# The first shift block of the adaLN modulation: from dot products on VectorE to f32 products with two columns on TensorE

## The chip, the cores and the metric

One Trainium2 chip, all 8 cores. Each core runs the same program on its own part of the batch, with no exchange between them. The metric is device time in microseconds (us) of the slowest core. Engines: PE is TensorE (PEld its weight loads), DVE is VectorE, ACT is ScalarE, POOL is GpSimd, SP is SyncE, which here only issues DMAs.

## The reference, cut to what matters

```
def ada_mod(cvec, w, b):
    m = silu(cvec) @ w + b                     # w_ada is 1024 x 9216
    return m.reshape(9, 1024)                  # nine blocks: shift, scale, gate for each of three norms

def modulate(x, g, shift, scale):
    return rmsnorm(x, g) * (1 + scale) + shift

x += 0.5 * gate1 * swiglu_1(modulate(x, g1, shift1, scale1))      # FFN 1
h  = modulate(x, g2, shift2, scale2)                              # mixer: projections, two attentions, output
x += 0.5 * gate3 * swiglu_2(modulate(x, g3, shift3, scale3))      # FFN 2
y  = rmsnorm(x, g_final)
```

There are two conditioning vectors on a core: c_ctx for its 1024 context tokens and one row of c for its 4096 latent tokens. Every modulation block is therefore needed twice. The code numbers the blocks m = 0 to 8; m = 0 is the shift of the first norm, m = 1 its scale, m = 2 its gate.

## The kernel before, in words

The whole program is one list of items that `sequence()` (line 90) writes out. Each engine's program walks through that list in order and issues what concerns it, so the list fixes the order of work on every engine and on both DMA-issuing queues. `Plan` (line 563) counts the semaphores through the list, and assigns PSUM banks (line 603) and the ring slots of the weights and of the modulation weights (lines 682 and 713). Tokens are handled in tiles of 512, features on partitions: P0 and P1 are context tiles, S0 to S7 latent tiles. FFN 1 runs over 22 hidden blocks j; for each, G and U are 8 matmuls of 128x128 weights with 512 bf16 columns (L913), ACT takes the tanh (L1117), DVE makes the product (L1293, L1300).

**The start**, where the change lies, is in the list: load tile P0; the 8 items `("ada", 1, c)` with `("adaf", 1)` behind the last; the squares of P0 summed on PE by f32 products with a matrix of ones (L951) and its 1/rms on ACT (L1102, L1104); the 8 items `("ada", 0, c)`, with the load of tile P1 behind the second, and `("adaf", 0)` behind the last; the eight `mod`/`modh` pairs of P0 (DVE L1283, ACT L1111); then G and U of P0 for j = 0 to 4, with the norm of P1 among them (squares L1093, sum L1272 and L1276 on DVE, L955 on PE); then G and U of P1 for j = 0 to 4, and then both tiles by turns.

**One ada item (before)**: 128 of the block's 1024 outputs. Its weights are 128 rows (one output each, on partitions) of 1024 f32, a DMA of 512 KB from `w_ada` into one of six slots WA. DVE multiplies them with silu(c), broadcast over the partitions, and sums along the row (L1250), once for each conditioning vector; each of the two adds 1 to the semaphore `dot`. The `adaf` item adds the bias for both vectors (L1258); for a scale block it also makes GS (L1263).

**Queues.** SP issues, in the order of the list: the vector c, the biases (L1473), the gains, six ada loads, three small tables, tile P0 (L1496), then each ada load (L1446) behind the item whose slot it takes, waiting on `dot` for that item; the load of P1 stands behind `("ada", 0, 1)` and so behind the loads of `("ada", 0, 6)` and `("ada", 0, 7)`. The first loads of block m = 2 follow, then the stores of the cast FFN weights to DRAM (L1556). POOL issues the casting loads of the FFN weights (f32 in DRAM to bf16 in the six slots WR, L1581): each reads 1 MB and writes 512 KB. The first six wait at L1577 for `dot` of `("ada", 0, 1)`. The two queues appear in the trace as q1 (hardware, SP) and q0 (software, POOL).

Of the kernel before, what the change touches and what calls it, by code (L numbers as in the profile page):

```python
# [414 lines left out]
def signals(it, rt=None):  # L415
    k = it[0]
    if k == "init":
        return {"ini": 3, "si": 1}
    if k == "lam":
        return {"lam": 5, "le": 1}  # L420
    if k == "ada":
        return {"dot": 2}
# [140 lines left out]
class Plan:  # L563
# [39 lines left out]
    def banks(self):  # L603
        ring = collections.deque([6, 7, 0, 1, 2, 3])
        self.bank = {}
        self.bank_free = {}
        owner = {}
        held = {}
# [73 lines left out]
    def ring(self, kinds, n):  # L682
# [28 lines left out]
        return loads, after, start  # L711

    def ada(self):
        free = [(-1, s) for s in range(6)]
        val = collections.Counter()
        self.wa = {}
        self.wa_after = collections.defaultdict(list)
        cut = self.pos["ldx", "S0"]
        items = [i for i, it in enumerate(self.seq) if it[0] == "ada"]
        for n, i in enumerate(items):  # L720
            if i > cut:
                free = [f for f in free if f[1] >= 4]
            free.sort()
            r, s = free.pop(0)
            assert r < i
            val[s] += 16
            it = self.seq[i]
            self.wa[it] = (s, val[s], self.at["dot", self.seq[r]] if r >= 0 else 0)
            e = r
            if n >= 16:  # L730
                e = max(r, items[n - 3])
            self.wa_after[e].append(it)
            free.append((i, s))
# [14 lines left out]
def build_nc():  # L748
# [6 lines left out]
    def din(name, shape, dt=F32):  # L755
        return nc.dram_tensor(name, list(shape), dt, kind="ExternalInput").ap()
# [8 lines left out]
    xs = din("xs", [8, 128, 8, ST])  # L765
    cvec = din("cvec", [1, 2 * D])
    w_ada = din("w_ada", [72, 128, D])
    b_ada = din("b_ada", [128, 72])
# [60 lines left out]
    LJ = sb("LJ", [128, 2, 64])  # L829
    SM = sb("SM", [128, 8])  # L830
    RG = sb("RG", [128, 24064], BF16)

# [35 lines left out]

    names = sorted(plan.total) + ["ini%d" % i for i in range(6)] + ["wl%d" % i for i in range(NW)] + ["dl%d" % i for i in range(ND)]
    names += ["wlc%d" % i for i in range(NW)] + ["dlc%d" % i for i in range(ND)]  # L870
# [37 lines left out]
    def tensor_program(e):  # L908
# [8 lines left out]
        for i, it in enumerate(seq):  # L917
# [21 lines left out]
            elif k == "O":  # L939
# [5 lines left out]
                else:  # L945
                    pe.wait_ge("ot", ot_done(TILES[t].src))
                proj(PSB[plan.bank[it]], wview(ld.slot), f % 2, TILES[t].ot, "o", it[3], it[4])
            elif k == "sq" and on_pe(it):
                pe.wait_ge("ini", 3)
# [39 lines left out]
            elif k == "PQ":  # L989
# [3 lines left out]
                for s, v in plan.bank_free[it]:  # L993
                    pe.wait_ge(s, v)
                pe.wait_ge("dot", 144)
                pe.wait_ge("kd", max(at["kd", x] for x in (("K", p, kc) if kc < 4 else ("Ks", p), ("Q", p, qc) if qc < 4 else ("Qs", p, qc))))
# [74 lines left out]
    def scalar_program(e):  # L1071
        act = Lane(e, S)
        act.wait_ge("ini0", 16)
        CBF = CB.rearrange("p g d -> p (g d)")
        e.activation(CBF, CBF, AF.Silu).then_inc(S["si"], 1)
        for i, it in enumerate(seq):
            k = it[0]
# [75 lines left out]
            elif k == "PQ":  # L1153
                _, p, u, bb = it
                act.wait_ge("pq", at["pq", it])
                act.wait_ge("pvp", b4.get("pvp", 0))
                act.wait_ge("dot", 144)
                e.activation(PTP[bb].rearrange("p (m k n) -> p m k n", m=2, k=2), S4.rearrange("p (m k n) -> p m k n", m=2, k=2),
                             AF.Exp, scale=0.125).then_inc(S["px"], 1)
            elif k == "PV" and len(it) == 3:  # L1160
                act.wait_ge("pvp", at["pvp", it])
                act.wait_ge("ot", b4.get("ot", 0))
                act.wait_ge("dot", 144)
                dst = OE if UNITS[it[2]][0] == "d" else OEP
# [24 lines left out]
    def vector_program(e):  # L1189
# [38 lines left out]
        for i, it in enumerate(seq):  # L1228
            k = it[0]
            b4 = before[i]  # L1230
            if k == "lam":
# [10 lines left out]
                e.tensor_scalar(HGAIN[:, 0:1], HGAIN[:, 0:1], 1.0 - LAM_INIT, None, ALU.mult).then_inc(S["lam"], 1)  # L1242
            elif k == "ada":
                _, m, c = it
# [7 lines left out]
            elif k == "adaf":  # L1252
                m = it[1]
                n = m // 3
                af = b4.get("af", 0)
                dve.wait_ge("dot", b4["dot"])
                for g in range(2):
                    e.tensor_tensor(out=MOD[:, g, 8 * m:8 * m + 8], in0=MOD[:, g, 8 * m:8 * m + 8], in1=BADA[:, 8 * m:8 * m + 8], op=ALU.add).then_inc(S["af"], 1)  # L1258
                if m % 3:
# [178 lines left out]
    def sync_program(e):  # L1438
# [3 lines left out]
        def load_ada(ada):  # L1442
            for it in ada:
                slot, val, free = plan.wa[it]
                sp.wait_ge("dot", free)
                e.dma_start(out=WA[slot], in_=w_ada[8 * it[1] + it[2]]).then_inc(S["wa%d" % slot], 16)  # L1446
# [22 lines left out]
        for i, it in enumerate(seq):  # L1469
            k = it[0]  # L1470
            b4 = before[i]
            if k == "init":
                e.dma_start(out=BADA[:, :], in_=b_ada[:, :]).then_inc(S["ini1"], 16)  # L1473
                e.dma_start(out=GAINS[:, :], in_=gains[:, :]).then_inc(S["ini2"], 16)
                load_ada(plan.wa_after[-1])
# [94 lines left out]
    def gpsimd_program(e):  # L1570
# [3 lines left out]
        def cast_w(loads):  # L1574
            for ld in loads:
                if ld.first:
                    pool.wait_ge("dot", at["dot", ("ada", 0, 1)])  # L1577
                    if ld.free:
                        pool.wait_ge(*ld.free)
                    pool.wait_ge("wb%d" % ld.slot, ld.val - 16)  # L1580
                    e.dma_start(out=WR[:, ld.slot, :], in_=f_w[ld.kind][ld.idx]).then_inc(S["wlc%d" % ld.slot], 16)  # L1581
# [114 lines left out]
def make_in_maps(inp):  # L1696
# [17 lines left out]
    def pc(v):  # L1714
# [4 lines left out]
    blkd[64:, 64:] = 1.0  # L1719
    qn, kn = f(inp["q_norm"][0]), f(inp["k_norm"][0])  # L1720
    shared = {
        "w_ada": np.ascontiguousarray(f(inp["w_ada"][0]).T).reshape(72, 128, D),
        "b_ada": np.ascontiguousarray(pc(f(inp["b_ada"][0]))),
# [13 lines left out]
    for core in range(8):  # L1737
        b, half = core // 2, core % 2
        order = np.concatenate([np.arange((1 - half) * OWN_TOK, (2 - half) * OWN_TOK),
                                np.arange(half * OWN_TOK, (half + 1) * OWN_TOK)])  # L1740
        m = dict(shared)
        m["xp"] = _fm(xp_all[4 * core:4 * core + 4].reshape(PROMPT_TOK, D))
        m["xs"] = _fm(xs_all[b][order])
        m["cvec"] = np.concatenate([f(inp["c_ctx"]), f(inp["c"])[b]]).reshape(1, 2 * D)
        m["cdk"] = np.ascontiguousarray(f(inp["cache_diff_k"][b, 0]).reshape(512, 4, 128).transpose(1, 2, 0))
        m["cgk"] = np.ascontiguousarray(f(inp["cache_gqa_k"][b, 0]).reshape(512, 128).T)
        m["cdv"] = np.ascontiguousarray(f(inp["cache_diff_v"][b, 0]).reshape(4, 128, 4, 128).transpose(2, 1, 0, 3).reshape(4, 128, 512))
        cg = f(inp["cache_gqa_v"][b, 0]).reshape(4, 128, 2, 64).transpose(1, 0, 2, 3)
        cgv = np.ones((128, 4, 3, 64), np.float32)
        cgv[:, :, 0] = cg[:, :, 0]  # L1750
        cgv[:, :, 2] = cg[:, :, 1]
        m["cgv"] = cgv.reshape(128, 768)
        ct = np.tile(C2[order].T, (2, 1)).reshape(128, 8, ST)
        st = np.tile(S2[order].T, (2, 1)).reshape(128, 8, ST)
        m["rope"] = np.ascontiguousarray(np.stack([ct, st], axis=2).transpose(1, 0, 2, 3))
        maps.append(m)
# [19 lines left out]
```

## Time and profile before

| | us |
|---|---|
| median of 3 runs | 3750.22 |
| lowest and highest of the 3 | 3558.37 and 3868.92 |
| the profiled execution's own time | 3554.05 |
| its span, on the slowest core (core 6) | 3552.5 |
| spans of the 8 cores in it | 3527.4 to 3552.5 |

The span runs from the first to the last instruction of a core. Times in the rows are counted from the span's start. "idle before <-releaser" names what ended the wait of an engine. The granted TensorE clock is given as a share of 2.4 GHz.

### The profile page before, as it was taken

To read this page: it belongs to the slowest core of one execution; us is meant where nothing else is said; L and a number is where in the kernel's file an instruction comes from. 1 tells how busy PE (TensorE), PEld (TensorE's weight loads), DVE (VectorE), ACT (ScalarE), POOL (GpSimd) and SP (SyncE) were. 2 spreads that over 40 slices of the span, in tenths; PEclk is the share of its full clock that TensorE was granted. 3 is DMA by queue.
4 is the path that set the end of the run, shared out by engine and by line. 5 is a ranking of instruction groups with operands and counts; after the bars stand their busy time and mean duration, and the time that the engine had idled before them with its cause. 6 is when DMAs were issued, how large, how long until landed. Compare 5 with 4: busy or idle time off the path is not lost.

```text
span 3552.5 us, 49541 instructions; the slowest of 8 cores (3527.4 to 3552.5 us)
## 1 busy us (share of the span) xinstructions
PE 3248.8 (91%) x15458; PEld 1382.6 (39%) x15762; DVE 2435.4 (69%) x2927; ACT 2013.8 (57%) x2520; POOL 80.3 (2%) x137
## 2 busy tenths in 40 slices
PE   3998799899989999998989999999999999999997
PEld 1443344444544444444433333333333333333343
DVE  6566379776367565555667778877887888778743
ACT  3123353454445343533468787787787878788631
POOL 0000100000100000000000000000000000000000
PEclk8999899999999999999999999999999999999999
DMA  8887868647654759675453334333433334233443
GB/s 245 174 214 215 229 210 283 195 148 210 207 161 145 223 185 230 193 223 173 141 172 99 118 101 161 101 116 102 158 109 108 108 100 164 95 114 101 153 151 112
DMA packets 144398, 572.69 MB, mean 161 GB/s; under 512 B 16624, under 2 KB 24304, under 8 KB 139760
## 3 DMA queue, kind: packets, MB, share of 16 engines
q1 hardware_dynamic: 128800, 491.57, 42.1%
q0 software_dynamic: 15344, 77.93, 10.8%
q8 instruction: 136, 2.23, 0.3%
q14 instruction: 118, 0.97, 0.1%
HBM read 542.50 MB, written 90.51 MB: 178 GB/s over the span
## 4 chain that ended last, share of the span: by engine, by line
PE 64%; DVE 12%; issue 9%; DMA 8%; ACT 5%; SPq 0%; DVEq 0%; ACTq 0%; POOL 0%; POOLq 0%
PE PSA L913 29%; PE PSA L936 13%; PE PSA L1060 11%; PE PSA L1041 7%; DVE RG L1436 4%; DMA WR<-s_gu 2%; ACT RG L1176 2%; DMA s_in<-WR 2%; DMA RG<-w_ada 2%; DMA RG<-rope 1%; PE PSA L982 1%; DVE FIN L1421 1%; DVE MT L1283 1%; DVE PSA L1250 1%; PE PSA L955 1%
## 5 line engine op out<-in xcount | busy, mean ns | idle before, releaser
L913 PE MATMUL PSA<-HB,WR 128*128 128x512 bf16 x6637 | 1568.0, 384 | 118.2 <-DMA WR<-s_gu 42.1
L1176 ACT ACTIVATE RG<-PSA 128x1024 bf16<-128x1024 f32 x1152 | 1114.1, 1022 | 289.6 <-PE PSA L1041 227.3
L913 PEld LDWEIGHTS PSA<-HB,WR 128*128 128x128 bf16 x6800 | 663.5, 99 | 960.2 <-issue 220.2
L1436 DVE TENSOR_TENSOR RG<-RG 128x2048 f32<-128x2048 f32 x272 | 622.0, 2287 | 11.7 <-DVE RG L1436 0.5
L936 PE MATMUL PSA<-HID,DR 128*128 128x512 bf16 x2588 | 599.1, 380 | 8.1 <-DMA DR<-w_dn 2.6
L1060 PE MATMUL PSA<-RG 128*128 128x512 bf16 x2218 | 589.3, 384 | 12.8 <-issue 7.1
L1293 DVE SCALAR_TENSOR_TENSOR TH<-TH,PSA 128x512 f32<-128x512 f32 x352 | 240.2, 682 | 334.9 <-ACT TH L1117 334.2
L1041 PE MATMUL PSA<-QTS,RG 64*128 64x512 bf16 x2304 | 382.2, 384 | 53.0 <-ACT RG L1176 48.2
L936 PEld LDWEIGHTS PSA<-HID,DR 128*128 128x128 bf16 x2640 | 257.5, 98 | 326.9 <-issue 28.4
L1117 ACT ACTIVATE TH<-PSA 128x512 f32<-128x512 f32 x352 | 208.3, 596 | 301.6 <-PE PSA L913 293.4
L1060 PEld LDWEIGHTS PSA<-RG 128*128 128x128 bf16 x2304 | 181.2, 98 | 310.7 <-issue 170.9
L1300 DVE TENSOR_TENSOR HID<-TH,PSA 128x512 bf16<-128x512 f32 x330 | 226.4, 686 | 84.2 <-PE PSA L913 52.0
L1093 ACT ACTIVATE SQ<-XB 128x512 f32<-128x512 f32 x240 | 144.1, 626 | 234.1 <-DVE XB L1311 148.6
L1111 ACT ACTIVATE HB<-MT,MOD 128x512 bf16<-128x512 f32 x208 | 144.2, 721 | 202.6 <-DVE MT L1283 202.1
L1041 PEld LDWEIGHTS PSA<-QTS,RG 64*128 64x128 bf16 x2304 | 111.1, 93 | 368.7 <-issue 348.6
L1311 DVE SCALAR_TENSOR_TENSOR XB<-PSA,GT,XB 128x512 f32<-128x512 f32 x168 | 124.9, 747 | 143.4 <-PE PSA L936 131.0
L1276 DVE TENSOR_TENSOR NS<-NS,SQ 128x512 f32<-128x512 f32 x186 | 128.2, 689 | 77.7 <-ACT SQ L1093 71.5
L1124 ACT ACTIVATE RG<-PSA 128x512 f32<-128x512 f32 x98 | 58.2, 595 | 206.8 <-PE PSA L913 198.5
L1283 DVE SCALAR_TENSOR_TENSOR MT<-XB,GS,RSTD 128x512 f32<-128x512 f32 x192 | 136.6, 746 | 10.6 <-ACT HB L1111 6.9
L1250 DVE SCALAR_TENSOR_TENSOR JUNK<-RG,FIN 128x1024 bf16<-128x1024 f32 x72 | 87.7, 1218 | 39.2 <-DMA RG<-w_ada 39.1
L1117 ACT ACT_TABLE_LOAD x61 | 78.3, 1283 | 32.8 <-PE PSA L913 31.6
L1338 DVE COPY FIN<-PSA 128x1024 f32<-128x1024 f32 x32 | 39.1, 1222 | 72.5 <-PE PSA L1060 72.4
(122 smaller groups left out, 1803.2 us busy)
## 6 DMA issues: line engine op xcount, KB each, us to landing
WR<-s_gu SPq DMA_DIRECT2D x308, 512.0 KB, 4.3
DR<-s_dn SPq DMA_DIRECT2D x112, 704.0 KB, 4.2
RG<-w_ada SPq DMA_DIRECT2D x72, 512.0 KB, 5.9
RG<-s_kt SPq DMA_DIRECT2D x96, 384.0 KB, 3.7
WR<-s_in SPq DMA_DIRECT2D x65, 512.0 KB, 6.4
RG<-s_vg SPq DMA_DIRECT2D x48, 576.0 KB, 3.8
RG<-s_vd SPq DMA_DIRECT2D x48, 384.0 KB, 3.1
XB<-xs SPq DMA_DIRECT2D x7, 2048.0 KB, 13.5
```

Of the source, the lines that this page charges most:

```text
L913: ins = e.matmul(dst, W[:, kc, half * 128:half * 128 + 128], HB[:, h, kc, :], start=(kc == 0), stop=(kc == 7))
L936: ins = e.matmul(PSB[plan.bank[it]], DR[:, ld.slot, j * 128:(j + 1) * 128], hid[:, j, :], start=(j == 0), stop=(j == NJ - 1))
L1041: ins = e.matmul(PSB[2 * h + m], KKT[third % 2][64 * m:64 * m + 64, kk * 128:(kk + 1) * 128], QTS[64 * m:64 * m + 64, c, :], start=True, s ...
L1060: ins = e.matmul(PSB[4 + m], v, PT[s % NPT][:, 1024 * h + 512 * m:1024 * h + 512 * m + 512], start=(step == 0 and h == 0), stop=(step == S ...
L1093: e.activation(SQ[:, c % 2, :], XT[TILES[t].x][:, c, :], AF.Square).then_inc(S["sq"], 1)
L1111: e.activation(HB[:, hslot(t, n), c, :], MT[:, b4.get("h", 0) % 2, :], AF.Identity, bias=MOD[:, group(t), 24 * n + c:24 * n + c + 1]).then ...
L1117: e.activation(TH[:, n % NTH, :], PSB[plan.bank[it]], AF.Tanh, scale=0.5).then_inc(S["th"], 1)
L1176: e.activation(PT[s % NPT][:, 1024 * h:1024 * h + 1024], PSA[:, 2 * h:2 * h + 2, :].rearrange("p b n -> p (b n)"), AF.Exp, scale=0.125).th ...
L1283: e.scalar_tensor_tensor(out=MT[:, w % 2, :], in0=XT[TILES[t].x][:, c, :], scalar=GS[:, group(t), 8 * n + c:8 * n + c + 1], in1=RSTD[:, :] ...
L1293: e.scalar_tensor_tensor(out=TH[:, n % NTH, :], in0=TH[:, n % NTH, :], scalar=1.0, in1=PSB[plan.bank[it]], op0=ALU.add, op1=ALU.mult).then ...
L1300: e.tensor_tensor(out=HIDS[TILES[it[1]].hid][:, it[2], :], in0=TH[:, n % NTH, :], in1=PSB[plan.bank[it]], op=ALU.mult).then_inc(S["hid"], 1)
L1436: e.tensor_tensor(out=ACC, in0=ACC, in1=PT[s % NPT], op=ALU.add).then_inc(S["ac"], 1)
```

## The change

The block m = 0 is computed on PE. Its weights are laid out by the host with the contraction on partitions: for each c, the slot holds eight 128x128 f32 matrices. A new input `cvt` (128 x 16) holds both conditioning vectors on partitions, ACT applies Silu to it as well (a second wait and activation behind the first). Each item `("ada", 0, c)` becomes 8 f32 matmuls of a 128x128 weight matrix with 2 columns into PSUM bank 3, counted by a new semaphore `dp`. The waits of the slots' next loads go by `dp` where the freed slot held a block-0 item. DVE no longer handles these items; `("adaf", 0)` waits for `dp` = 8 and reads the sums out of PSUM. POOL's first casting loads wait for `dot` of `("ada", 1, 6)` in place of `("ada", 0, 1)`. Where the code waited for all 144 counts of `dot` it now waits for the total, 128. The other eight blocks stay as they are.

```diff
@@ def signals
     if k == "init":
-        return {"ini": 3, "si": 1}
+        return {"ini": 3, "si": 2}
...
+    if k == "ada" and it[1] == 0:
+        return {"dp": 1}
@@ Plan.banks
-        owner = {}
+        owner = {3: ("af", self.at["af", ("adaf", 0)])}
@@ Plan.ada
+    def ada_done(self, it):
+        name = "dp" if it[1] == 0 else "dot"
+        return name, self.at[name, it]
...
-            self.wa[it] = (s, val[s], self.at["dot", self.seq[r]] if r >= 0 else 0)
+            self.wa[it] = (s, val[s], self.ada_done(self.seq[r]) if r >= 0 else None)
@@ tensor_program
+            elif k == "ada" and it[1] == 0:
+                slot, val, _free = plan.wa[it]
+                pe.wait_ge("wa%d" % slot, val)
+                pe.wait_ge("si", 2)
+                for kc in range(8):
+                    ins = e.matmul(PSB[3][:, 2 * it[2]:2 * it[2] + 2], WA[slot][:, 128 * kc:128 * kc + 128], CT[:, 2 * kc:2 * kc + 2], start=(kc == 0), stop=(kc == 7))
+                ins.then_inc(S["dp"], 1)
@@ scalar_program
+        act.wait_ge("ini6", 16)
+        e.activation(CT[:, :], CT[:, :], AF.Silu).then_inc(S["si"], 1)
@@ vector_program
-            elif k == "ada":
+            elif k == "ada" and it[1]:
...
-                dve.wait_ge("dot", b4["dot"])
+                if m:
+                    dve.wait_ge("dot", b4["dot"])
+                    dots = [MOD[:, g, 8 * m:8 * m + 8] for g in range(2)]
+                else:
+                    dve.wait_ge("dp", 8)
+                    dots = [PSB[3][:, 0:16].rearrange("p (c g) -> p g c", g=2)[:, g, :] for g in range(2)]
@@ sync_program
-                sp.wait_ge("dot", free)
+                if free:
+                    sp.wait_ge(*free)
...
                 e.dma_start(out=BADA[:, :], in_=b_ada[:, :]).then_inc(S["ini1"], 16)
+                e.dma_start(out=CT[:, :], in_=cvt[:, :]).then_inc(S["ini6"], 16)
@@ gpsimd_program
-                    pool.wait_ge("dot", at["dot", ("ada", 0, 1)])
+                    pool.wait_ge("dot", at["dot", ("ada", 1, 6)])
@@ make_in_maps
+    w_ada = np.array(f(inp["w_ada"][0]).T).reshape(72, 128, D)
+    w_ada[0:8] = w_ada[0:8].reshape(8, 128, 8, 128).transpose(0, 3, 2, 1).reshape(8, 128, D)
```

## Rows read from the trace of the kernel before

**Rows 1.** The page, part 1: busy time and share of each engine
```profile
PE 3248.8 (91%) x15458; PEld 1382.6 (39%) x15762; DVE 2435.4 (69%) x2927; ACT 2013.8 (57%) x2520; POOL 80.3 (2%) x137
```

**Rows 2.** The chain that ended last, 0 to 95 us: start, length, what
```profile
12.13 16.61 DMA RG<-w_ada
...
60.44 3.58 PE PSA L913 x8
```

**Rows 3.** The timeline of DVE at the start: start, length, instructions [idle before]
```profile
28.90 1.23 DVE L1250 SCALAR_TENSOR_TENSOR JUNK<-RG,FIN 128x1024 bf16<-128x1024 f32 x1 [5.13 <-DMA RG<-w_ada]
...
34.09 0.24 DVE L1263 SCALAR_TENSOR_TENSOR GS<-MOD,GAINS 128x8 f32<-128x8 f32 x2
34.25 1.22 DVE L1250 SCALAR_TENSOR_TENSOR JUNK<-RG,FIN 128x1024 bf16<-128x1024 f32 x1
...
52.83 0.24 DVE L1258 TENSOR_TENSOR MOD<-MOD,BADA 128x8 f32<-128x8 f32 x2
53.05 1.41 DVE L1283 SCALAR_TENSOR_TENSOR MT<-XB,GS,RSTD 128x512 f32<-128x512 f32 x2
```

**Rows 4.** The timeline of PE, 0 to 110 us
```profile
28.16 10.62 PE L951 MATMUL PSA<-SQ,ONESF 128*128 128x512 f32 x16 [28.16 <-ACT SQ L1093]
60.44 9.28 PE L913 MATMUL PSA<-HB,WR 128*128 128x512 bf16 x32 [21.65 <-ACT HB L1111]
...
90.39 19.80 PE L913 MATMUL PSA<-HB,WR 128*128 128x512 bf16 x89 [2.68 <-ACT HB L1111]
```

**Rows 5.** The timeline of ACT, 0 to 110 us
```profile
40.94 0.63 ACT L1104 ACTIVATE RSTD<-RSTD 128x512 f32<-128x512 f32 x1
...
65.87 1.14 ACT L1093 ACTIVATE SQ<-XB 128x512 f32<-128x512 f32 x2
```

**Rows 6.** The timeline of the issuing queues SP and POOL
```profile
1.51 0.42 SPq L1473 DMA_DIRECT2D BADA<-b_ada  x1
...
31.41 0.33 SPq L1446 DMA_DIRECT2D RG<-w_ada  x1
...
39.04 0.33 SPq L1446 DMA_DIRECT2D RG<-w_ada  x1
39.42 0.42 SPq L1496 DMA_DIRECT2D XB<-xp  x1
39.62 3.38 POOL L1581 DMA_DIRECT2D WR<-w_gu  x6 [38.92 <-DVE PSA L1250]
```

**Rows 7.** Groups by line and shape, PEld and PE: count | busy us, mean ns
```profile
L951 PEld LDWEIGHTS PSA<-SQ,ONESF 128*128 128x128 f32 x16 | 3.7, 253 | 34.3 <-issue 34.2
...
L970 PE MATMUL PSA<-WR,HB 128*128 128x128 bf16 x320 | 19.5, 219 | 0.0
...
L951 PE MATMUL PSA<-SQ,ONESF 128*128 128x512 f32 x16 | 10.6, 811 | 28.2 <-ACT SQ L1093 28.2
```

**Rows 8.** The timeline of PEld at 28 and at 37 us
```profile
28.13 0.50 PEld L951 LDWEIGHTS PSA<-SQ,ONESF 128*128 128x128 f32 x2 [28.13 <-issue]
...
37.66 0.30 PEld L951 LDWEIGHTS PSA<-SQ,ONESF 128*128 128x128 f32 x2 [0.81 <-issue]
```

**Rows 9.** A window of 5 us: engines' busy time, PEclk, DMA share, GB/s
```profile
45.00:50.00 5.00, 0.00 (x0) 0.00 (x0) 5.00 (x9) 0.00 (x0) 0.00 (x0) 0.50 0.99 237
```

**Rows 10.** DMA queues in 30:38, 43:45 and 60:65 us: packets, MB, share of 16 engines
```profile
q1 hardware_dynamic: 771, 2.79, 100.1%
...
q0 software_dynamic: 2, 0.01, 3.6%
...
q0 software_dynamic: 153, 0.56, 67.6%
q1 hardware_dynamic: 155, 0.57, 32.2%
```

**Rows 11.** DMA issues of those at 31.41, 39.04 and 39.42: us to landing last
```profile
RG<-w_ada SPq DMA_DIRECT2D x1, 512.0 KB, 6.6
...
RG<-w_ada SPq DMA_DIRECT2D x1, 512.0 KB, 5.9
...
XB<-xp SPq DMA_DIRECT2D x1, 2048.0 KB, 15.8
```

More of the change, by code:

```diff
@@ L766, in build_nc @@
     cvec = din("cvec", [1, 2 * D])
+    cvt = din("cvt", [128, 16])
     w_ada = din("w_ada", [72, 128, D])
@@ L830, in build_nc @@
     SM = sb("SM", [128, 8])
+    CT = sb("CT", [128, 16])
     RG = sb("RG", [128, 24064], BF16)
@@ L867, in build_nc @@
     S4 = PSA[:, 4:6, :].rearrange("p b n -> p (b n)")
-    names = sorted(plan.total) + ["ini%d" % i for i in range(6)] + ["wl%d" % i for i in range(NW)] + ["dl%d" % i for i in range(ND)]
+    names = sorted(plan.total) + ["ini%d" % i for i in range(7)] + ["wl%d" % i for i in range(NW)] + ["dl%d" % i for i in range(ND)]
     names += ["wlc%d" % i for i in range(NW)] + ["dlc%d" % i for i in range(ND)]
@@ L994, in tensor_program @@
                     pe.wait_ge(s, v)
-                pe.wait_ge("dot", 144)
+                pe.wait_ge("dot", plan.total["dot"])
                 pe.wait_ge("kd", max(at["kd", x] for x in (("K", p, kc) if kc < 4 else ("Ks", p), ("Q", p, qc) if qc < 4 else ("Qs", p, qc))))
@@ L1156, in scalar_program @@
                 act.wait_ge("pvp", b4.get("pvp", 0))
-                act.wait_ge("dot", 144)
+                act.wait_ge("dot", plan.total["dot"])
                 e.activation(PTP[bb].rearrange("p (m k n) -> p m k n", m=2, k=2), S4.rearrange("p (m k n) -> p m k n", m=2, k=2),
@@ L1162, in scalar_program @@
                 act.wait_ge("ot", b4.get("ot", 0))
-                act.wait_ge("dot", 144)
+                act.wait_ge("dot", plan.total["dot"])
                 dst = OE if UNITS[it[2]][0] == "d" else OEP
@@ L1255, in vector_program @@
                 af = b4.get("af", 0)
-                dve.wait_ge("dot", b4["dot"])
+                if m:
[4 more added lines that the diff above has]
+                    dots = [PSB[3][:, 0:16].rearrange("p (c g) -> p g c", g=2)[:, g, :] for g in range(2)]
                 for g in range(2):
-                    e.tensor_tensor(out=MOD[:, g, 8 * m:8 * m + 8], in0=MOD[:, g, 8 * m:8 * m + 8], in1=BADA[:, 8 * m:8 * m + 8], op=ALU.add).then_inc(S["af"], 1)
+                    e.tensor_tensor(out=MOD[:, g, 8 * m:8 * m + 8], in0=dots[g], in1=BADA[:, 8 * m:8 * m + 8], op=ALU.add).then_inc(S["af"], 1)
                 if m % 3:
@@ L1720, in make_in_maps @@
     qn, kn = f(inp["q_norm"][0]), f(inp["k_norm"][0])
+    w_ada = np.array(f(inp["w_ada"][0]).T).reshape(72, 128, D)
+    w_ada[0:8] = w_ada[0:8].reshape(8, 128, 8, 128).transpose(0, 3, 2, 1).reshape(8, 128, D)
     shared = {
-        "w_ada": np.ascontiguousarray(f(inp["w_ada"][0]).T).reshape(72, 128, D),
+        "w_ada": w_ada,
         "b_ada": np.ascontiguousarray(pc(f(inp["b_ada"][0]))),
@@ L1744, in make_in_maps @@
         m["cvec"] = np.concatenate([f(inp["c_ctx"]), f(inp["c"])[b]]).reshape(1, 2 * D)
+        m["cvt"] = np.ascontiguousarray(m["cvec"].reshape(2, 8, 128).transpose(2, 1, 0).reshape(128, 16))
         m["cdk"] = np.ascontiguousarray(f(inp["cache_diff_k"][b, 0]).reshape(512, 4, 128).transpose(1, 2, 0))
```

## The prediction

> **What bounds the kernel now.** I read the page first. PE is busy for 91% of the span [rows 1], so in the steady stages the time is PE's, and an edit to DVE work can pay only where PE stands still. The edit touches the first 60 us, so next comes the chain that ended last in that stretch: it runs through a wait for a DMA of modulation weights (12.13 to 28.74 us) and reaches PE's first FFN matmul at 60.44 us [rows 2]. What happens between is read off the timelines. DVE resumes at 28.90 us with the last two scale items, has GS at 34.1 to 34.3 us, then works on block 0 from 34.25 us up to its bias add at 52.83 us; the first `mod` of P0 follows at 53.05 us [rows 3]. PE sums the squares of P0 from 28.16 to 38.78 us, then idles 21.65 us for HB, starts G of P0 at 60.44 us, and is dense from 90.39 us on [rows 4]. 1/rms of P0 is ready at 40.94 + 0.63 = 41.57 us [rows 5]. So block 0 on DVE is what ends last before P0's modulation: 11.5 us later than 1/rms. From the bias add to the first G are 60.44 - 52.83 = 7.61 us, and from there to dense PE 29.95 us, a chain of DVE and ACT steps on P1 that the change leaves alone. Whatever moves the bias add of block 0 moves the dense part by as much, and nothing behind it has a start of its own in time: casting loads and ada loads wait for slots that PE and DVE free.
>
> **Removed.** 8 items, about 18.5 us of DVE (34.25 to 52.83 us) [rows 3]. If the shift were free, the first `mod` could follow 1/rms, 11.5 us earlier (11.1 with the 0.4 us below). That is the ceiling.
>
> **Added ahead of everything.** One more small DMA on SP before the ada loads: 0.42 us as that of the biases [rows 6]. It may vanish behind the transfers; I count +0.4 us from here on. Silu on 16 columns on ACT lies in the time in which ACT waits for tile P0; at most 0.63 us by a 512-column activation [rows 5], hidden. The bias add reading PSUM: two instructions of 0.12 us as now [rows 3], up to 0.2 us more.
>
> **Added on PE, the main term.** PE takes its queue in order, and block 0 stands behind the squares. So it can't begin before 38.78 + 0.4 = 39.2 us, though the weights of four items have long landed. Each f32 product is two weight loads and two matmuls in the trace: the 8 square products give 16 of each [rows 4, 7]. 64 products are 128 passes of a 128x128 f32 load and a 2-column matmul. No row has such a pass. Bounds: below, the 0.061 us (19.5 us over 320) between bf16 matmuls of 128 columns, each with its own load [rows 7]; above, 10.62 / 16 = 0.66 us, a pass with 512 f32 columns [rows 4]. The nearest rows are the f32 loads themselves, as 2 columns leave the matmul next to nothing: two loads take 0.30 us together at 37.66 us, and 0.50 us at 28.13 us, PE's first [rows 8], so 0.15 us a pass on a warm array, 0.25 us on a cold one; the mean duration of such a load is 0.253 us [rows 7].
>
> Which clock holds? PE has two levels here, and at 45 to 50 us, some microseconds after the squares, the granted clock reads 0.50, that is 1.2 GHz [rows 9]. In the changed kernel PE isn't idle there, but its columns are so few that I expect the clock to fall all the same after the first two blocks. The sum: 39.2 + 2 x 16 x 0.15 = 44.0 us; six blocks cold, 6 x 16 x 0.25 = 24.0, give 68.0 us. DVE, idle since 34.7 us, adds the bias at 68.2 us; first G at 68.2 + 7.6 = 75.8 us, against 60.44: **+15.4 us**. In general the delay is 128 x pass - 13.4 us; it breaks even at 0.105 us a pass.
>
> The Trainium skill (TensorE: Matmul & The Clock Gate, "LDWEIGHTS (loading the stationary operand)") puts a load at its columns over 1.2, in ns: an estimate of 107 ns for 128 columns. By it alone the 128 passes would be 13.7 us, almost exactly the break-even, and the delay about nothing. The loads above measure longer [rows 7, 8], and I go by them.
>
> **The DMA queues.** The first six casting loads go from the dot of `(0, 1)` to that of `(1, 6)`, which is also what released SP's load at 31.41 us [rows 6]. POOL's first issue stood 0.7 us behind its release [rows 6], so now 32.5 us in place of 39.62. Between 43 and 45 us the cast queue had moved 2 packets [rows 10]: it flows 5.4 us after the first issue, so from about 37.9 us. That is ahead of some ada loads of block 0. What sharing costs is in the packet counts: alone, SP's queue moved 771 packets in 8 us; with the cast queue active both move the same number, 155 and 153 in 5 us [rows 10]. A 512 KB ada load (128 rows, about 144 packets) thus needs 1.5 us alone and 4.65 us beside casts. `(0, 4)`, issued at 31.41, landed at 38.0 us [rows 6, 11] and is just through; `(0, 5)` then lands at 42.9, `(0, 6)` at 47.5, `(0, 7)` at 52.2 us, against 39.04 + 5.9 = 44.9 us before [rows 6, 11]. The loads of `(0, 6)` and `(0, 7)` now wait for PE's first and second block, 41.6 and 44.0 us, instead of DVE's (39.04 us for the second); both are in the queue before their turn. PE needs `(0, 7)` at 64.0 us, so all this is hidden, with 12 us to spare. If the passes ran at 0.107 us or less, the cover would be gone and the landing would bind. Behind it in SP's queue is tile P1: issued at 44.5 us instead of 39.42 [rows 6]. Behind `(0, 7)`, and with a duration of 15.8 us at worst as before [rows 11], it lands by 68 us; ACT needs it at 65.87 + 15.4 = 81 us [rows 5]. Hidden. The FFN weights come earlier than before and PE later: no wait. Bank 3 is free long before the fifth G or U needs it. The other eight blocks, their slots and waits move with the rest.
>
> **The sum.** 3554.05 + 15.4 = **3569 us**, against the profiled execution's 3554.05. The median of the three runs shown is 3750.22; they spread by 310 us, the lowest is 3558.37. My forecast is one of the same kind of execution as the profiled one; a change of +0.4% holds against any of them. Under 2%, some 71 us, a measurement of this kernel can hardly tell a difference from none.
>
> **The rivals.**
> - *The array stays at 2.4 GHz.* Loads count as work and the clock holds: 39.2 + 128 x 0.15 = 58.4 us, G at 66.2 us, +5.8: **3560 us**. For it: PE has an instruction running all the time. Against: two columns of 512 are next to no multiplying.
> - *The delay is taken up later.* PE waits for 9% of the span [rows 1]; if a transfer that doesn't move with the start ends one of those waits, the 15 us are absorbed: **3554 us**. Against: loads wait for slots.
> - *Not slower: short passes.* At the lower bound of 0.061 us a pass, PE would be through at 47.0 us but for the load of `(0, 7)`: issued after two blocks, 41.2 us, it lands 5.9 us later at best [rows 11], 47.1 us; its block to 48.1 us; G at 55.9 us, -4.5: **3549.5 us**. With the load at 52.2 us instead it is +0.6. This case needs both less than 0.105 us a pass and no sharing with the casts. The intended 11 us are out of reach by PE's order alone.
> - *Slower by over 2%: f32 passes cost what they cost for 512 columns.* One mechanism: a fixed time of the f32 mode. At 0.66 us, 84.5 us on PE: +71 us; at the mean matmul of 0.811 us [rows 7] +90: **3644 us**. It decides from 0.66 us a pass. Against it: bf16 matmuls of 128 columns follow each other in 0.061 us, so time goes with columns.
>
> **How the numbers follow.** Forecast 0.50, clock stays up 0.27, absorbed 0.10, not slower 0.08, f32 passes long 0.05. The range: below, 3549.5 less the 4 us by which the lowest timed run and the profiled one differ, 3545 us. Above, load and matmul may overlap badly: 0.25 + 0.219 us (the mean 128-column matmul [rows 7]) would be +47 us; I go halfway between that and the forecast, with the run's spread, to 3595 us. Left out: the long passes, and the rest of the bad overlap. All cases but one, and the whole range, lie within 2%: faster 0.01, same 0.94, slower 0.05. No case reaches faster by 2%: even the ceiling is 11 us, 0.3%.
>
> **What would show it.** PE: 128 f32 loads from about 39 us, right behind the squares, the first blocks in 2.4 us each and later ones in 4 us, with PEclk falling to 0.50 by 50 us; the last at about 68 us. DVE: idle from 34.7 to 68 us, bias add there. `(0, 7)` landed by 52 us, and no wait of PE for w_ada. First G near 76 us, dense PE near 106 us. POOL's first cast at 32.5 us. I am wrong if the first G comes at or before 60 us, if a block waits for its weights, if the clock stays at 1.00, or if the shift at 90 us isn't there at the end of the span.

## The result, and the profile after

| | before | after |
|---|---|---|
| median of 23 executions each, us | 3565.8 (3554.3 to 4010.8) | 3596.9 (3562.8 to 3977.8) |
| ratio of the undisturbed ones | | 1.0031 [1.0017, 1.0046] |
| profiled execution, its span | 3554.05 | 3571.99, 3570.5 (core 5) |
| first G, mean of the 8 cores | 59.7 | 68.8 |

The change makes the kernel slower by 0.31% [0.17%, 0.46%], 11 us of 3560 (6 to 16): well inside 2%, and still more than nothing. In some executions all cores of a die run at a lower granted clock, whatever the kernel; these lift the two medians over all executions by different amounts, so the ratio leaves them out.

The page's first part, beside [rows 1]:

```profile
PE 3310.0 (93%) x15890; PEld 1411.9 (40%) x15890; DVE 2418.0 (68%) x2895; ACT 2014.1 (56%) x2521; POOL 80.1 (2%) x137
```

DVE has lost 17.4 us, the 18.5 us that were removed as near as two executions agree. PE has 61.2 us more, of which the new products are 25; before lacks some records of its matmuls (15458 beside 15762 loads), after has as many of the one as of the other. So totals don't tell what the change costs, and the start has to be read. The chain that ended last (start, length, what), beside [rows 2]:

```profile
28.52 7.49 PE PSA L966 x10
...
39.09 24.98 PE PSA L961 x128
64.38 0.76 DVE MT L1305
...
71.76 3.59 PE PSA L921 x8
```

Before, the chain reached the first FFN matmul through DVE's dots; this piece of it stands just ahead of the first `mod`:

```profile
51.52 1.21 DVE PSA L1250 x2
```

Now it runs through the 128 passes on PE (L961). The timelines of PE, DVE, the issuing queues and ACT, beside [rows 3 to 6]:

```profile
28.52 10.57 PE L966 MATMUL PSA<-SQ,ONESF 128*128 128x512 f32 x16 [28.52 <-ACT SQ L1110]
38.92 25.12 PE L961 MATMUL PSA<-CT,RG 128*128 128x2 f32 x128
71.76 8.87 PE L921 MATMUL PSA<-HB,WR 128*128 128x512 bf16 x32 [7.71 <-ACT HB L1128]
...
101.33 13.97 PE L921 MATMUL PSA<-HB,WR 128*128 128x512 bf16 x64 [2.90 <-ACT HB L1128]
```

```profile
34.26 0.24 DVE L1285 SCALAR_TENSOR_TENSOR GS<-MOD,GAINS 128x8 f32<-128x8 f32 x2
64.16 0.24 DVE L1280 TENSOR_TENSOR MOD<-PSA,BADA 128x8 f32<-128x8 f32 x2 [29.65 <-PE PSA L961]
64.38 1.42 DVE L1305 SCALAR_TENSOR_TENSOR MT<-XB,GS,RSTD 128x512 f32<-128x512 f32 x2
```

```profile
31.59 12.38 SPq L1469 DMA_DIRECT2D RG<-w_ada  x4
44.02 0.62 SPq L1520 DMA_DIRECT2D XB<-xp  x1
```

```profile
32.17 3.38 POOL L1605 DMA_DIRECT2D WR<-w_gu  x6 [31.47 <-DVE PSA L1267]
```

```profile
77.20 1.14 ACT L1110 ACTIVATE SQ<-XB 128x512 f32<-128x512 f32 x2
```

DVE has GS at 34.26 us as before and then waits 29.65 us for PE. Block 0, which ended at 52.83 us on DVE, ends at 64.16 us. The first G follows 7.6 us behind the bias add and the third group of them, from which PE is dense, 29.6 us behind the first: 7.61 and 29.95 us before. So nothing but the end of block 0 moved the start: +11.3 us on core 5 against the core of [rows 4], +9.1 us in the mean of the cores (68.8 against 59.7 us).

The granted clock is in the windows of L961's instructions (stretch, us; PE busy (x), PEld busy (x), PEclk, DMA share, GB/s), beside [rows 9]:

```profile
39.00:40.00 1.00, 1.00 (x11) 1.00 (x10) 1.00 0.95 188
40.00:41.00 1.00, 1.00 (x11) 1.00 (x11) 1.00 0.84 209
41.00:42.00 1.00, 1.00 (x8) 1.00 (x8) 0.66 1.09 209
42.00:43.00 1.00, 1.00 (x6) 1.00 (x6) 0.50 1.02 201
...
50.00:60.00 10.00, 10.00 (x48) 10.00 (x48) 0.50 1.05 269
```

A count in brackets is of the records that touch the window, and the records of passes overlap, so 11 in a microsecond are some 9 passes. A pass (one f32 load of 128 columns, one matmul of 2) takes 0.11 us at 2.4 GHz: SP's issue at 40.84 us, released by the 16th, stands 1.9 us behind the first pass, and in e2 below 40 of them take 4.52 us. At 1.2 GHz it takes 0.21 us (48 in 10 us). PE counts as busy all the time, and the clock falls all the same, between 41 and 42 us. By 43 us every pass costs about twice what the first did. On the eight cores the fall stands 2.4 to 5.3 us behind the first pass.

The transfers, DMA queues in 36:38, 40:42 and 42:44 us (packets, MB, share of 16 engines) and the issues at 40.84 and 43.64 us and of tile P1 (last number: us to landing), beside [rows 10, 11]:

```profile
q0 software_dynamic: 74, 0.30, 95.2%
q1 hardware_dynamic: 30, 0.08, 11.2%
...
q0 software_dynamic: 56, 0.19, 57.9%
q1 hardware_dynamic: 56, 0.23, 38.6%
...
q0 software_dynamic: 80, 0.32, 93.0%
q1 hardware_dynamic: 38, 0.09, 16.6%
...
RG<-w_ada SPq DMA_DIRECT2D x1, 512.0 KB, 10.0
...
RG<-w_ada SPq DMA_DIRECT2D x1, 512.0 KB, 12.2
...
XB<-xp SPq DMA_DIRECT2D x1, 2048.0 KB, 21.8
```

The casting loads flow already at 36 us, 4 us after their first issue. From 38 to 42 us both queues move about the same number of packets, as in [rows 10], but from 42 to 44 us the casting queue moves 80 and SP's 38: the packets are not shared equally all the time. The load of `(0, 7)`, which took 5.9 us, now takes 12.2 us, and that of `(0, 6)` 10.0 us. `(0, 7)` lands at 43.64 + 12.2 = 55.8 us; PE wants it about 60.6 us, 16 passes before its end, and P1 lands at 65.8 us, wanted at 77.20. PE has no wait for modulation weights on its list: all this is hidden, behind passes at half clock.

### The profile page after: what moved, and what is told of

Read it like the earlier page. It is cut to its first block, busy times and chain, and to the rows that moved or that the text cites. A ratio compares the mean times of both kernels' runs of the same rounds, so it can differ in the third digit from the quotient of the medians.

```text
span 3570.5 us, 50060 instructions; the slowest of 8 cores (3542.6 to 3570.5 us)
## 1 busy us (share of the span) xinstructions
PE 3310.0 (93%) x15890; PEld 1411.9 (40%) x15890; DVE 2418.0 (68%) x2895; ACT 2014.1 (56%) x2521; POOL 80.1 (2%) x137
## 4 chain that ended last, share of the span: by engine, by line
PE 66%; DVE 11%; issue 8%; DMA 8%; ACT 5%; SPq 1%; DVEq 0%; ACTq 0%; POOL 0%; POOLq 0%
PE PSA L921 30%; PE PSA L944 12%; PE PSA L1075 11%; PE PSA L1056 7%; DVE RG L1458 4%; ACT RG L1193 2%; DMA WR<-s_gu 2%; DMA s_in<-WR 2%; DMA RG<-w_ada 1%; PE PSA L997 1%; DMA RG<-rope 1%; DVE PSA L1267 1%; DVE FIN L1443 1%; DVE MT L1305 1%; PE PSA L1081 1%
## 5 line engine op out<-in xcount | busy, mean ns | idle before, releaser
L921 PE MATMUL PSA<-HB,WR 128*128 128x512 bf16 x6800 | 1589.4, 385 | 92.1 <-DMA WR<-s_gu 36.4
L944 PE MATMUL PSA<-HID,DR 128*128 128x512 bf16 x2640 | 609.9, 383 | 12.3 <-DMA DR<-w_dn 7.5
L1075 PE MATMUL PSA<-RG 128*128 128x512 bf16 x2304 | 601.7, 384 | 3.8 <-DVE FIN L1360 3.6
L1322 DVE TENSOR_TENSOR HID<-TH,PSA 128x512 bf16<-128x512 f32 x330 | 226.5, 686 | 85.8 <-PE PSA L921 55.4
L1267 DVE SCALAR_TENSOR_TENSOR JUNK<-RG,FIN 128x1024 bf16<-128x1024 f32 x64 | 78.0, 1219 | 34.9 <-DMA RG<-w_ada 25.9
```

Of the source, the lines that this page charges most:

```text
L921: ins = e.matmul(dst, W[:, kc, half * 128:half * 128 + 128], HB[:, h, kc, :], start=(kc == 0), stop=(kc == 7))
L944: ins = e.matmul(PSB[plan.bank[it]], DR[:, ld.slot, j * 128:(j + 1) * 128], hid[:, j, :], start=(j == 0), stop=(j == NJ - 1))
L1075: ins = e.matmul(PSB[4 + m], v, PT[s % NPT][:, 1024 * h + 512 * m:1024 * h + 512 * m + 512], start=(step == 0 and h == 0), stop=(step == S ...
L1322: e.tensor_tensor(out=HIDS[TILES[it[1]].hid][:, it[2], :], in0=TH[:, n % NTH, :], in1=PSB[plan.bank[it]], op=ALU.mult).then_inc(S["hid"], 1)
```

## The experiments

My theory when they began: the 0.21 us pass sets the end of block 0, since PE's clock has fallen, and the clock fell for want of columns; the sharing of the DMA queues is hidden, but only as long as the passes are slow. The rivals: the loads of `w_ada` set the end of block 0 and the passes hide behind them; the delay is lost or taken up elsewhere on the way; a pass costs 0.2 us whatever the clock does.

In the table the first G is the mean of the 8 cores' first bf16 matmul of 512 columns in each profiled execution. It moves by up to a microsecond between executions of one kernel (68.8 and 69.3 us for after, 57.8 and 56.9 us for the split of e8 and e10), where the time moves by several, so it carries most of the verdicts. For before it stands on one profiled execution.

| run | first G, us | time |
|---|---|---|
| before | 59.7 | |
| after | 68.8 | 1.0031 [1.0017, 1.0046] |
| e1_casts_late | 68.5 | one execution, 3582.3 |
| e2_half_passes | 64.7 | one execution, 3568.9 |
| e3_half_late | 55.4 | one execution, 3552.7 |
| e4_double_passes | 95.5 | four executions, 3592.8 to 4016.3; the lowest beside 3560.5 |
| e5_cols128 | 64.4 | two executions, 3584.1 and 3668.4 |
| e6_cols128_late | 59.0 | 1.0003 [0.9968, 1.0038] |
| e7_split5_3 | 57.9 | 0.9983 [0.9951, 1.0015] |
| e8_split4_4_cols128 | 57.8 | 0.9966 [0.9933, 0.9999] |
| e9_split4_4_late | 55.8 | six executions, the two lowest 3565.0 and 3566.9 beside about 3568 |
| e10_split4_4_again | 56.9 | 0.9989 [0.9978, 1.0001] |
| e11_after_again | 69.3 | 1.0033 [1.0011, 1.0055] |

**Do the transfers or the passes bound block 0?** First only the release of the casting loads is moved, to PE's second block, so that they start at 38.3 to 44.3 us.

```
-                    pool.wait_ge("dot", at["dot", ("ada", 1, 6)])
+                    pool.wait_ge("dp", 2)
```

> The changed kernel, with POOL's first casting loads released by PE's second block (dp 2, about 43.5 us) in place of the dot of (1, 6) (31.5 us). My theory: PE's passes set the end of block 0 and the sharing of the DMA queues is hidden, so the loads of block 0 land some 6 to 9 us earlier, the 128 passes still end 25 us after they begin, and the first G stays at 25.1 + 7.7 us behind the first pass (71.8 us on core 5). The rival, that the casts' place in the queue is what delays the start: the first G comes at least 4 us earlier.

The loads of `(0, 6)` and `(0, 7)` landed 3.4 to 7.5 us after their issue over the cores, instead of 10.0 to 15.4, and the start did not move (68.5 against 68.8 us). Timeline of PE, core 0 of e1:

```profile
39.46 22.79 PE L961 MATMUL PSA<-CT,RG 128*128 128x2 f32 x128
69.96 9.61 PE L921 MATMUL PSA<-HB,WR 128*128 128x512 bf16 x32 [7.71 <-ACT HB L1128]
```

So in the changed kernel the sharing costs nothing, as forecast. Then half of block 0's passes, which leaves half of the contraction of the first shift out; once with the casting loads where the change has them, once with them late.

```
-                for kc in range(8):
-                    ins = e.matmul(..., start=(kc == 0), stop=(kc == 7))
+                for kc in range(4):
+                    ins = e.matmul(..., start=(kc == 0), stop=(kc == 3))
```

> Half of the contraction of block 0 is left out (4 products per item instead of 8, 64 passes), so the shift of the first norm is a partial sum. My theory: on passes alone PE would end some 10 to 11 us after its first one, at about 50 us; but then the cover of the DMA queues is gone, since the load of (0, 7) lands only at 52 to 56 us, and block 0 ends about 2 us behind that landing: first G at 62 to 66 us, with PE waiting for w_ada. The rival, that DMA never matters here: first G at about 58 us.

> Both edits: half of block 0's contraction left out, and the casts released by PE's second block. My theory: with short passes the casts' place decides, so here (0, 7) lands at about 47 us and the first G at 56 to 59 us, 5 to 8 us ahead of the run with half the passes and early casts. The rival (casts never matter): both at the same time within 1 us.

Timeline of PE, core 0 of e2:

```profile
39.31 4.52 PE L961 MATMUL PSA<-CT,RG 128*128 128x2 f32 x40
45.34 1.84 PE L961 MATMUL PSA<-CT,RG 128*128 128x2 f32 x8 [1.51 <-DMA RG<-w_ada]
50.18 1.83 PE L961 MATMUL PSA<-CT,RG 128*128 128x2 f32 x8 [3.00 <-DMA RG<-w_ada]
55.00 1.84 PE L961 MATMUL PSA<-CT,RG 128*128 128x2 f32 x8 [2.98 <-DMA RG<-w_ada]
64.55 9.09 PE L921 MATMUL PSA<-HB,WR 128*128 128x512 bf16 x32 [7.71 <-ACT HB L1128]
```

and core 7 of e3:

```profile
36.73 11.47 PE L961 MATMUL PSA<-CT,RG 128*128 128x2 f32 x64
55.92 8.87 PE L921 MATMUL PSA<-HB,WR 128*128 128x512 bf16 x32 [7.72 <-ACT HB L1128]
```

With half the passes PE waits before each of the last three items, about 4.8 us apart, and the start comes only 4.1 us earlier than after's; the same kernel with the casts late has no such wait and starts 9.3 us earlier still, more than I gave it. The passes of e3 take 9.1 to 11.5 us over the cores in place of 22.5 to 25.1, 13.6 us less in the mean, and 13.4 us arrive at the first G. Both halves of the theory stand: the passes bound the changed kernel, and the shared queue is next, close behind. On five cores of e3 the first G stood 8.3 to 9.2 us behind the last pass instead of 7.7 or 8.1, and it waited for a cast FFN weight there: the third bound, met again below.

**Does the delay reach the end?** Every product of block 0 computed twice, 256 passes.

```
-                for kc in range(8):
+                for kc in range(16):
...
+                    (kc % 8 in place of kc in the operands, start and stop)
```

> Each product of block 0 is made twice (256 passes; the second round restarts the sum, so the result is the same). My theory: 128 more passes at the half clock, 0.21 us each, so the first G moves by 25 to 28 us against the changed kernel, to about 98 us, and all of it reaches the end: the ratio to the kernel before is 1.003 + 27/3560 = 1.0107 (1.009 to 1.012). The rival, that later stretches take a late start up: the ratio stays below 1.006 though the first G moves by 27 us.

Timeline of PE, core 2 of e4:

```profile
40.06 49.84 PE L961 MATMUL PSA<-CT,RG 128*128 128x2 f32 x256
98.00 9.49 PE L921 MATMUL PSA<-HB,WR 128*128 128x512 bf16 x31 [8.10 <-ACT HB L1128]
```

and the window of the same instructions:

```profile
45.00:90.00 45.00, 44.90 (x213) 44.81 (x212) 0.50 0.81 225
```

The clock stays at 0.50 for as long as the stream lasts, 45 us of it. The first G comes 26.7 us after that of the changed kernel, 35.8 us after that of before. Four executions came of it: 3592.8, 3645.6, 3862.0 and 4016.3 us. The lowest, the profiled one, stands 32.3 us above the median of before beside it (3560.5), and the mean span of its eight cores is 31.5 us longer than that of before on the same chip (3578.0 against 3546.5). The next one, 3645.6 us, is 53 us longer still, which nothing at the start explains, so the size rests on one execution. Most of the 35.8 us arrives at the end, far above the rival's ceiling (a ratio of 1.006, 21 us); that a few microseconds are taken up on the way isn't excluded.

**Is it the clock, or the f32 load?** The same 128 passes, with a moving operand of 128 columns in place of 2 (the others hold ones and values of other products, and their sums are never read): 64 times the columns. If a pass is 0.2 us by itself it gets longer; if columns hold the clock, shorter. Once with the casts early, once late.

```
-    CT = sb("CT", [128, 16])
+    CT = FIN[:, 2048:2192]
...
+                pe.wait_ge("ini", 4)
                 for kc in range(8):
-                    ins = e.matmul(PSB[3][:, 2 * it[2]:2 * it[2] + 2], ..., CT[:, 2 * kc:2 * kc + 2], ...)
+                    ins = e.matmul(PSB[3][:, 2 * it[2]:2 * it[2] + 128], ..., CT[:, 2 * kc:2 * kc + 128], ...)
...
+        e.memset(CT[:, 16:144], 1.0).then_inc(S["ini"], 1)
```

> The changed kernel with 128 columns per product instead of 2: the moving operand is widened with ones, each item's first two output columns are the wanted ones and the rest is overwritten or ignored, so the result is the same. My theory: what made the passes long is the half clock, and the clock fell because two columns give the array next to nothing to do. With 128 columns the clock stays at 1.00 and a pass takes 0.11 to 0.13 us though it does 64 times the columns: 128 passes in 14 to 17 us instead of 25. The load of (0, 7) then binds as in the run with half the passes: first G at 62 to 65 us (mean of the cores; the changed kernel 68.8). The rival, that a pass is bound by its load alone and the clock falls all the same: passes of 0.2 us or more and a first G at 69 us or later.

> 128 columns per product, and the casts released by PE's second block (dp 2). My theory: full clock and no queue sharing ahead of the last load, so block 0 ends 14 to 17 us behind the first pass and the first G comes at 58 to 62 us (mean of the cores), as in the kernel before (59.7); ratio 0.999 to 1.001. The rival (clock falls whatever the columns): first G at 68 us or later, ratio 1.003.

Timeline of PE, core 6 of e6:

```profile
37.55 14.45 PE L962 MATMUL PSA<-FIN,RG 128*128 128x128 f32 x128
59.72 8.79 PE L921 MATMUL PSA<-HB,WR 128*128 128x512 bf16 x32 [7.72 <-ACT HB L1129]
```

and its windows (stretch, us; busy time and count of PE, PEld, DVE, ACT, POOL; PEclk, DMA share, GB/s):

```profile
40.00:45.00 5.00, 5.00 (x47) 5.00 (x46) 0.00 (x0) 0.50 (x1) 3.06 (x6) 1.00 0.48 140
45.00:50.00 5.00, 5.00 (x47) 5.00 (x46) 0.00 (x0) 0.00 (x0) 0.31 (x1) 1.00 1.05 297
```

The same windows of the changed kernel:

```profile
40.00:45.00 5.00, 5.00 (x31) 5.00 (x31) 0.00 (x0) 1.77 (x3) 0.00 (x0) 0.63 1.00 189
45.00:50.00 5.00, 5.00 (x25) 5.00 (x25) 0.00 (x0) 0.00 (x0) 0.00 (x0) 0.50 1.01 220
```

Both have PE and PEld busy for the whole 5 us. In the second window the one is granted 1.00 and shows 47 records, the other 0.50 and 25. The 128 passes take 14.45 us on every core of e6 (0.113 us each) against 22.5 to 25.1 us over the cores of the changed kernel. A pass of 2 columns took 0.11 us too while the clock was at 1.00 (above), so the clock is the whole difference. With the clock held, the first G comes at 59.0 us, where before has it (59.7). The ratio, 1.0003 [0.9968, 1.0038], fits that, but its interval also holds the 1.0031 of the changed kernel, so the time alone doesn't tell the two apart. Of the three rivals, the fixed price of an f32 load falls.

With the casts early, e5 gets half of that. Timeline of PE, core 4:

```profile
37.89 10.88 PE L962 MATMUL PSA<-FIN,RG 128*128 128x128 f32 x96
50.49 2.02 PE L962 MATMUL PSA<-FIN,RG 128*128 128x128 f32 x16 [1.72 <-DMA RG<-w_ada]
54.41 2.02 PE L962 MATMUL PSA<-FIN,RG 128*128 128x128 f32 x16 [1.90 <-DMA RG<-w_ada]
```

96 passes at 0.113 us, then PE waits twice for its weights: the first G is at 64.4 us, and 59.0 us in e6. What hid the sharing was the slow clock. On all cores the clock holds at 1.00 through the 96 passes; on two of them it falls to 0.50 behind the first or the second of these waits.

**Can the products help at all?** PE can't begin before the squares are through, and DVE is idle from then on. So the items are split: the first on DVE, the last on PE, and both work at once. Five and three items with 2 columns; four and four with 128; in both the casting loads are released at the dot of `(0, 1)`, in e9 at that of `(0, 3)`.

```
+TE = 5        (4 in e8 and e9)
+def on_te(it):
+    return it[0] == "ada" and it[1] == 0 and it[2] >= TE
...
-            elif k == "ada" and it[1] == 0:
+            elif on_te(it):
...
-                    pool.wait_ge("dot", at["dot", ("ada", 1, 6)])
+                    pool.wait_ge("dot", at["dot", ("ada", 0, 1)])
```

> Block 0 shared out: items 0 to 4 on VectorE as before, items 5 to 7 on TensorE with two columns; the casts released by the dot of (0, 1) as before. My theory: VectorE is through with its items at about 45 us (mean), PE with its three at 45 to 48 us, bound by the landing of (0, 7) at about 44 us plus one block; first G at 54 to 56 us, 4 to 6 us ahead of the kernel before, and the ratio 0.9985 (0.997 to 1.000). The rival, that the start isn't on the path to the end: ratio 1.000 or above though the first G comes 4 us earlier.

> Block 0 shared out four and four, the TensorE items with 128 columns, casts released as in the kernel before. My theory: blocks of 1.8 to 2 us on PE at the full clock, so that the landing of (0, 7) at about 44 us is what ends last; VectorE is through at 43 us; first G at 52.5 to 55 us (mean of the cores), ratio 0.998 (0.9965 to 0.9995). If the clock fell with 128 columns too, first G at 55 us or later.

> As the split four and four with 128 columns, but POOL's first casting loads wait for VectorE's last item of block 0 (dot of (0, 3), about 42.5 us) instead of the dot of (0, 1) (39 us). My theory: the loads of (0, 6) and (0, 7) land before the cast queue flows, so no item of PE waits for weights after 46 us and block 0 ends at about 46 us on all cores; first G then at 54 to 56 us instead of 57.8 (mean of the cores), unless the first cast FFN weights, which landed 15.6 us behind their issue in the kernel before, come later than HB: then the first G stands at 57 to 59 us with HB ready before it. Ratio 0.997 (0.995 to 0.999) either way.

The first two missed: 57.9 and 57.8 us. Timeline of PE, core 2 of e8:

```profile
37.83 5.57 PE L969 MATMUL PSA<-FIN,RG 128*128 128x128 f32 x48
47.54 3.45 PE L969 MATMUL PSA<-FIN,RG 128*128 128x128 f32 x16 [4.14 <-DMA RG<-w_ada]
59.09 9.38 PE L928 MATMUL PSA<-HB,WR 128*128 128x512 bf16 x31 [8.09 <-ACT HB L1136]
```

PE has the first three of its items through by 43.4 us and waits 4.14 us for `(0, 7)`, issued at about 38.6 us and landed 8.8 us later, since it shares with the casts. By then PE has stood still and its 16 passes take 3.45 us, the half-clock price; the granted clock in the windows of the same core:

```profile
46.00:47.00 1.00, 0.00 (x0) 0.00 (x0) 0.00 (x0) 0.00 (x0) 0.00 (x0) 1.00 1.17 283
48.00:50.00 2.00, 2.00 (x11) 2.00 (x11) 0.00 (x0) 0.00 (x0) 0.00 (x0) 0.50 0.99 260
```

So it went on six of the eight cores, with waits of 2.3 to 5.1 us; on cores 0 and 5 the load came in time and the clock held. I had placed the casts by the start of block 0, not by its last load. Released two dots later, core 0 of e9:

```profile
46.05 2.02 PE L969 MATMUL PSA<-FIN,RG 128*128 128x128 f32 x16 [1.37 <-DMA RG<-w_ada]
57.29 9.11 PE L928 MATMUL PSA<-HB,WR 128*128 128x512 bf16 x31 [9.22 <-DMA WR<-w_gu]
```

The wait for `w_ada` is down to 1.37 us, and what ends the wait of the first G is no longer HB but its cast weight: HB was ready some 1.6 us earlier. The start is now between two transfers that want the same time. 55.8 us is what this order gives, 4 us ahead of before, where the ceiling was 11.

**Do the splits beat before?** e8 and the changed kernel once more, side by side on one chip.

> The split four and four with 128 columns again, unchanged, on another chip. Expected: the first G at 56 to 59 us (mean of the cores; 57.8 in its first run, where PE waited for the load of (0, 7)), ratio to the kernel before 0.9985 (0.997 to 1.000), worked out as 2 us less of 3560 at the first G; the 0.9966 of its first run is then mostly chance.

> The changed kernel again, unchanged, beside the two above on the same chip. Expected: passes of 0.2 us at the half clock, first G at 68 to 70 us (mean of the cores), ratio to the kernel before 1.0026 (1.001 to 1.0045), worked out as 9.1 us at the first G.

1.0033 [1.0011, 1.0055] for the changed kernel, 0.9989 [0.9978, 1.0001] for the split. The intervals don't meet, so the split is faster than the change. Against before, e8 gave 0.9966 [0.9933, 0.9999] and 0.9989 [0.9978, 1.0001], with a start 1.9 and 2.8 us earlier: a gain of that size fits both, and neither quite settles it. That e9 gains more time than e8 was not measured.

## Why the prediction came out as it did

The forecast was +15.4 us by a delay of block 0 on PE; the ratio is +11 us [6, 16], and the delay is that of block 0 on PE. Two steps failed in size: the six cold blocks, a term of the sum, and the upper end of the range. Step by step:

- **What bounds the start: right.** Before, DVE's block 0; the chain behind the bias add is untouched (7.6 and 29.6 us).
- **When the passes begin: right.** 39.2 us forecast, 38.92 on core 5, 33.6 to 39.9 over the cores, right behind the squares. 128 loads, 128 matmuls.
- **The first two blocks: right in sum, by two errors.** 4.8 us at 0.15 us a pass. SP's loads of `(0, 6)` and `(0, 7)`, released by PE's first and second block, were issued at 40.84 and 43.64 us: 1.9 and 2.8 us, 4.7 together. The warm pass was shorter than I had it (0.11 us) and on this core the clock fell earlier, within the second block. The agreement is luck: on six of the eight cores the clock held through both, and they took 3.7 us.
- **The other six: the term that was mis-sized.** 0.25 us a pass, 24.0 us, taken from one pair of loads on a cold array [rows 8]; they took 64.04 - 43.64 = 20.4 us, 0.21 us a pass. With the 0.3 us of the start that is the whole miss of 4.0 us at the bias add (64.16 for 68.2) and at the first G (71.76 for 75.8) on core 5. In the mean of the cores the miss is larger, +9.1 us for +15.4: the 128 passes took 23.5 us for the forecast 28.8.
- **Why the clock fell: right, and shown.** "PE isn't idle there, but its columns are so few": e5 and e6 change the columns of the products, and through an unbroken stream of 96 and of 128 passes the clock stays at 1.00 on every core.
- **The rule that I weighed against the rows:** the Trainium skill (TensorE: Matmul & The Clock Gate, "LDWEIGHTS (loading the stationary operand)") gives an estimate of 107 ns for this load, and by it the change would break even. The passes at full clock agree, 0.11 us with 2 columns and 0.113 us with 128, and so does the first G of e6, 59.0 us beside 59.7. The changed kernel ran most of its passes at half the clock, and there they took twice as long, 0.21 us: the estimate holds for a clock that this stream doesn't keep.
- **The DMA queues: right in what they cost, somewhat off in when.** POOL's first cast at 32.17 (32.5 forecast), equal packets in both queues for part of the time; but the casts flowed from about 36 us, not 37.9, from 42 to 44 us they took 80 packets to SP's 38, and `(0, 7)` landed at 55.8, not 52.2 us. It was hidden (e1). "If the passes ran at 0.107 us or less, the cover would be gone": e5's passes at 0.113 us already wait. The threshold was too low by my own figures: PE reaches `(0, 7)` after 112 passes, and 39.2 + 112 x 0.116 is 52.2 us. The later landing did the rest.
- **The 0.4 us of one more small DMA: open.** SP issued P0's load at 8.34 us, 7.86 before. The starts of the squares differ by more than that from core to core, and no run isolates it.
- **The rivals.** "The clock stays up": not here, but in e6 for 128 columns, and a pass is then 0.113 us and not the 0.15 us that I gave this rival. "The delay is taken up later": in the main no (e4). "Short passes" needs both a full clock and no sharing, as said; with both, the first G of e6 is 0.7 us ahead of before's, not the 4.5 us of 0.061 us a pass. "f32 passes long": no.
- **How the numbers follow: the step that failed.** The upper end, 3595 us, went halfway to a worse overlap of load and matmul "with the run's spread". Halfway is 3585 us, and the 10 us on top have no row; at the lower end I had taken the spread from two low executions 4 us apart. The median over all 23 executions is 3596.9 us, 2 us above the upper end, though the profiled one (3571.99) is 3 us from the forecast and the interval of the ratio, 6 to 16 us, still holds +15.4. What was too narrow was not a term of the sum but the spread between executions: of this kernel they go from 3562.8 to 3977.8 us, and the three of before that I had were 310 us apart. That said plainly that a median could lie well above its lowest.

## What to carry to other kernels

Products of few columns can keep PE's queue full and its clock low: here 128 passes of 2 columns took 22.5 to 25.1 us, and 128 passes of 128 columns 14.45 us. Before work is moved to an engine that stands idle, ask when that engine's queue gets to it: PE could not begin before the squares were through, at 39 us, with DVE by then 5 us into the same work, and sharing the items between both was better than moving them. And a transfer that a slow step hides is the next bound once that step is made faster: both repairs of the passes (half of them, or 128 columns) paid in full only with the casting loads moved behind the loads that PE waits for, 55.4 for 64.7 us and 59.0 for 64.4 us.

## What the hardware showed that I had not expected

- The granted clock fell to 0.50 with PE and PEld at 100% busy in every window, 2.4 to 5.3 us behind the first pass over the cores, and stayed there for 45 us (e4). Busy time does not tell the clock.
- More work ran faster: 64 times the columns in 36 to 42% less time (14.45 us against the 22.5 to 25.1 us over the cores).
- At the full clock a pass of an f32 load of 128 columns takes 0.11 us with a 2-column matmul and 0.113 us with a 128-column one: 126 more columns cost next to nothing. I had feared their sum, 0.47 us.
- The casting queue starts late and unevenly: its packets flow 4 us after the first issue here, 5.4 us after it in the kernel before. Beside it SP's queue moved as many packets in some stretches (56 and 56 in 40:42 us) and half as many in another (38 to 80 in 42:44 us).
